# Projection turns, first scores and the head norm placed elsewhere in a two-block transformer kernel

### What does this kernel compute?

```python
def hybrid_layer(...):                      # twice; the second time for the latent rows only
    shift, scale, gate = jnp.split(mod_lat[:, None, :], 3, axis=-1)   # mod = silu(c) @ w_mod + b_mod
    h_lat = rms_norm(x, norm_g) * (1.0 + scale) + shift
    qc, kvc, kr, dq, dk, dv, sq, sk, sv, z, gm = split_cols(h @ w_in)
    ya = dense_attend(...)                                            # r = 0
    yb = diff_post(diff_attend(dq, dk, dv, lam), subln, lam_init)     # r = 1
    yc = swa_latent(...)                                              # r = 2
    x = x + gate * merge_branches((ya, yb, yc), z, gm, w_branch, w_out)

def diff_post(o, subln, lam_init):          # the head norm: per row and head, over 128 columns
    return (rms_norm(o, subln) * (1.0 - lam_init)).reshape(b, n, DIFF_HEADS * DIFF_V)

def merge_branches(ys, z, gm, w_branch, w_out):
    for r, y in enumerate(ys):
        terms.append(jax.nn.sigmoid(gr) * ((y * jax.nn.silu(zr)) @ w_branch[r]))
    return (terms[0] + terms[1] + terms[2]) @ w_out

def second_block(x, ...):
    for i in range(4):                      # mixers a, b, c, a
        x = x + mixer(rms_norm(x, norm_gain[i]))
```

### What was edited?

- The modulation unit (1, 3), of the second layer, moves from the first layer's third branch to behind the second layer's norm.
- In a unit of four chunks TensorE turns the projection of the unit before ahead of the last chunk, and not behind it; the other two engines read those turned tiles before this unit's own results.
- The first two scores of r = 1 and r = 2 are computed behind the first chunk of the last value projection, and not ahead of it.
- The squares of the head norm go to the place of the turned queries and are taken and reduced by tile, all but the last tile's ahead of the attention's last steps. Y is not scaled in a pass of its own: the gating of r = 1 multiplies by the norm's factor, head by head. The second map's combination of one attention item becomes a function, and the last item's comes at the end of the step with the scores.
- In the second block the turned halves of x are read with two more chunks of weights prepared behind them, ahead of the norm; the first halves are turned one chunk later.

```diff
@@ -183,6 +183,7 @@
             modulation_due()
         else:
             steps.append(("norm", l, ALL_TILES))
+            mod(1, 3)
             mod(1, 4)
         steps.append(("turn_h", l))
@@ -223,7 +224,7 @@
                 gemm("gm", ("gm", l, r, j), qt, ("h", l), w_in, D, OFF_GM + D * r + 512 * j, 512, j=j)
             if r == 2:
                 steps.append(("gates", l, (0, 1) if l == 0 else (1,)))
-            if l == 0:
+            if l == 0 and r < 2:
                 mod(1, 1 + r)
             for j in range(2):
                 if r == 2 and j == 1:
@@ -248,10 +249,15 @@
         for j in range(2):
             if j:
                 steps.append(("attend_first", l, 1, qt))
-            gemm("value", ("dv", l, j), ALL_TILES, ("h", l), w_in, D, OFF_DV + 512 * j, 512, j=j)
+            gemm("value", ("dv", l, j), ALL_TILES, ("h", l), w_in, D, OFF_DV + 512 * j, 512, j=j,
+                 head=(l, 1, qt) if j else None)
             if pend:
                 with_turn(pend.pop(0))
-        steps.append(("attend", l, 1, qt))
+        scored = len(qt) * HEADS[1]
+        steps.append(("attend", l, 1, qt, FIRST, scored))
+        steps.append(("head_squares", l, qt[:-1]))
+        steps.append(("attend", l, 1, qt, scored))
+        steps.append(("head_squares", l, qt[-1:]))
         steps.append(("head_norm", l, qt))
         finish(1)
@@ -260,7 +266,8 @@
             pend.append(gemm("rope", ("sq", l, j), qt, ("h", l), w_in, D, OFF_SQ + 512 * j, 512, j=j, name="sq"))
             with_turn(pend.pop(0))
         steps.append(("attend_first", l, 2, qt))
-        gemm("value", ("sv", l), ALL_TILES, ("h", l), w_in, D, OFF_SKV + SKV, SKV, j=0)
+        gemm("value", ("sv", l), ALL_TILES, ("h", l), w_in, D, OFF_SKV + SKV, SKV, j=0,
+             head=(l, 2, qt))
         with_turn(pend.pop(0))
         steps.append(("attend", l, 2, qt))
         finish(2)
@@ -523,6 +530,12 @@
         before_norm = {before[1].key for before, step in zip(busy, busy[1:]) if before[0] == "gemm" and
                        step[0] in ("norm", "mla_norm")}
+        def turns_inside(u):
+
+            return len(u.chunks) >= 4
+
+        first_unit = {0: ("av", 0, 0), 1: ("bqk", 0, 0, 0), 2: ("cx", 0), 3: ("av", 3, 0)}
+
         def stage_free(eng, key):
             n = stage_no[key]
@@ -584,6 +597,10 @@
         def halves(a):
             return a.rearrange("p (a c) -> p a c", a=2)
+
+        def squares(t):
+
+            return QT[:, :, P * t:P * t + P]
         def items(l, r, qt):
             return [(t, h) for t in qt for h in range(HEADS[r])]
@@ -762,6 +779,11 @@
                 for n, (src, k0, kt, col, width) in enumerate(u.chunks):
                     while late and late[0][0] <= n:
                         turn(*late.pop(0)[1])
+                    if u.more.get("head") and n == 1:
+                        l, r, qt = u.more["head"]
+                        attend(l, r, qt, 0, FIRST)
+                    if turned and turns_inside(u) and n == len(u.chunks) - 1:
+                        turn_qk(turned)
                     if u.more.get("tail") and n in (1, 2):
                         l, r, qt = u.more["tail"]
                         done = len(items(l, r, qt))
@@ -796,7 +818,7 @@
                                 S.same("w_used", c, f"bank{b}_filled")
                         elif t == u.tiles[-1]:
                             mm.then_inc(*S.up("w_used", c))
-                if turned:
+                if turned and not turns_inside(u):
                     turn_qk(turned)
             def turn(key, parts, pool="turn", after=()):
@@ -836,7 +858,7 @@
                 turn_late(1, pieces[4:8])
             def turn_h2(i, half):
-                turn_late(1, [(("turn", "h2", i, k // 2),
+                turn_late(1 if half else 2, [(("turn", "h2", i, k // 2),
                                [(X[:, t, P * kk:P * kk + P], 256 * (kk - k) + P * (t - 2))
                                 for kk in (k, k + 1) for t in LAT_TILES], "turn4",
                                [("x_updated", (1 + i, t, half))
@@ -872,7 +894,8 @@
                     once(S.emptied(({0: ("ukv", l, h // 2), 1: ("dv", l, h // 4), 2: ("sv", l)}[r], kt)))
             def attend_first(l, r, qt):
-                attend(l, r, qt, 0, FIRST)
+                if r == 0:
+                    attend(l, r, qt, 0, FIRST)
             def attend(l, r, qt, start=FIRST, stop=None):
                 todo = items(l, r, qt)
@@ -1135,6 +1162,10 @@
             def gemm(u, turned):
                 if u.key in before_attention:
                     load_table(ACT.Exp)
+                if turned and turns_inside(u):
+                    prepare(u.last + PART_SLOTS - 1)
+                    turn_qk(turned)
+                    turned = None
                 prepare(u.last + PART_SLOTS)
                 for n, t in enumerate(u.tiles):
                     take_out(u, t)
@@ -1230,9 +1261,6 @@
                                              **x_scale(u, t)).then_inc(*S.up("spare_written", key))
                     elif u.kind == "gm":
                         j = u.more["j"]
-                        if u.key[2] == 1:
-
-                            act.wait_ge(*S.at("head_squares_read", u.key[1]))
                         nc.scalar.activation(G[:, t, 512 * j:512 * j + 512], src[:, :],
                                              ACT.Sigmoid).then_inc(*S.empties(key))
                     elif u.kind == "a_v":
@@ -1344,6 +1372,8 @@
                         last = nc.scalar.activation(HH[:, k + q, 0:256], ps(key)[:, 256 * q:256 * q + 256],
                                                     ACT.Identity, scale=VCOL[:, col:col + 1])
                     last.then_inc(*S.up("turned_high", key))
+                if half:
+                    prepare(by_key[first_unit[i]].first + 2 + PART_SLOTS)
             def mla_norm(l, part, tiles):
                 unit, cols, at = C_PART[part]
@@ -1423,19 +1453,19 @@
                 slot = n % PT_SLOTS
                 nc.scalar.copy(PTS[:, 512 * slot:512 * slot + nk], ps(key)[:, 0:nk]).then_inc(*S.empties(key))
-            def head_norm(l, qt):
-
-                prepare(by_key[("z", l, 1, 0)].first + 2 + PART_SLOTS)
-                act.wait_ge(*S.filled(("o", l, 1, qt[-1], 1)))
-                load_table(ACT.Sqrt)
-                for t in qt:
+            def head_squares(l, tiles):
+                for t in tiles:
                     for g in range(2):
                         act.wait_ge(*S.emptied(("o", l, 1, t, g)))
-                    last = nc.scalar.activation(G[:, t, :], Y[:, t, :], ACT.Square)
-                    last.then_inc(*S.up("head_squares", (l, t)))
+                    nc.scalar.activation(squares(t), Y[:, t, :].rearrange("p (h f) -> p h f", h=DH),
+                                         ACT.Square).then_inc(*S.up("head_squares", (l, t)))
+
+            def head_norm(l, qt):
+                load_table(ACT.Sqrt)
                 act.wait_ge(*S.at("head_variance", l))
                 nc.scalar.activation(STAT[:, 1, 8 * qt[0]:32], STAT[:, 1, 8 * qt[0]:32],
                                      ACT.Sqrt).then_inc(*S.up("head_deviation", l))
+                prepare(by_key[("z", l, 1, 0)].first + 2 + PART_SLOTS)
             def turn_y(l, r, qt):
                 a = P * qt[0]
@@ -1664,7 +1699,14 @@
                         else:
                             y = U[:, t - 2, cols]
                             name, k2 = "wide_gated", (u.more["i"], t, j)
-                        v.tensor_tensor(y, y, sg, ALU.mult).then_inc(*S.up("spare_read", key))
+                        if kind == "z" and u.more["r"] == 1:
+                            for q in range(4):
+                                f, h = slice(P * q, P * q + P), 8 * t + 4 * j + q
+                                ins = v.scalar_tensor_tensor(out=y[:, f], in0=y[:, f], scalar=STAT[:, 2, h:h + 1],
+                                                             in1=sg[:, f], op0=ALU.mult, op1=ALU.mult)
+                        else:
+                            ins = v.tensor_tensor(y, y, sg, ALU.mult)
+                        ins.then_inc(*S.up("spare_read", key))
                         S.same(name, k2, "spare_read")
                     elif kind == "branch":
                         l, r = u.more["l"], u.more["r"]
@@ -1958,21 +2002,8 @@
                                 link(mx)
                                 mx = v.tensor_tensor(NM[:, i % 8, 0:1], NM[:, i % 8, 0:1], NSINK[:, l, h:h + 1], ALU.min)
                             mx.then_inc(*S.up("neg_max", key))
-                    if r == 1 and 1 <= i <= len(todo):
-
-                        t, h = todo[i - 1]
-                        nk = P * len(key_tiles(t))
-                        c = CC[:, (i - 1) % 4, :]
-                        dve.wait_ge(*S.emptied(("s", l, r, t, h, 1)))
-                        dve.wait_ge(*S.emptied(("s", l, r, t, h, 0)))
```

(45 more changed lines are left out.)

### Where does the old version spend its time?

The page is one execution under the profiler, slowest core; times in us unless marked ns, Lnnn a source line. Parts: engine busy times, 40 slices in busy tenths (PEclk is TensorE's granted clock), DMA queues, the critical chain, the costliest instruction groups (busy, mean ns, idle before and its releaser), DMA issues.

```text
span 2548.8 us, 33350 instructions
## 1 busy us (share of the span) xinstructions
PE 2443.8 (96%) x12709; PEld 2015.2 (79%) x12709; DVE 1503.2 (59%) x2482; ACT 1239.9 (49%) x2323; POOL 23.4 (1%) x43
## 2 busy tenths in 40 slices
PE   5999999899999999899999999999999998999999
PEld 2978787777788887687877888878888887888787
DVE  5563334574448644665646667665769846556565
ACT  5652322563227433464425546555456555554643
POOL 1000000000000000000000000000000000000000
PEclk8999999999999999999999999999999999999999
DMA  7412332112321133342631441556555561655554
GB/s 221 126 59 77 123 124 83 50 59 77 113 83 43 50 91 116 105 144 79 190 91 50 133 144 39 169 183 194 162 168 181 190 191 42 197 179 175 181 171 135
DMA packets 164673, 317.86 MB, mean 125 GB/s; under 512 B 10314, under 2 KB 22516, under 8 KB 164004
## 3 DMA queue, kind: packets, MB, share of 16 engines
q1 hardware_dynamic: 161812, 303.75, 38.0%
q0 software_dynamic: 2704, 11.98, 1.6%
HBM read 312.55 MB, written 3.15 MB: 124 GB/s over the span
## 4 chain that ended last, share of the span: by engine, by line
PE 84%; DVE 9%; ACT 4%; issue 2%; DMA 1%; SPq 1%; ACTq 0%; DVEq 0%
PE bank L790 23%; PE bank L792 23%; PE bank L791 23%; PE bank L809 6%; PE bank L925 5%; DVE neg_max L1956 2%; DVE w_low_part L1579 2%; PE bank L887 1%; ACT w_high_part L1123 1%; PE bank L898 1%; DMA w_raw<-in_w_mod_dram 1%; PE bank L983 1%; SPq L623 0%; PE bank L1050 0%; PE bank L904 0%
## 5 line engine op out<-in xcount | busy, mean ns | idle before, releaser
L1579 DVE TENSOR_TENSOR w_low_part<-w_raw,w_high_part 128x1024 fp32r<-128x1024 f32 (+3 forms) x592 | 692.5, 1189 | 651.4 <-ACT w_high_part L1123 649.2
L1123 ACT ACTIVATE w_high_part<-w_raw 128x1024 fp32r<-128x1024 f32 (+3 forms) x592 | 602.5, 1032 | 799.5 <-PE bank L792 782.0
L790 PE MATMUL bank<-w_high_part,h_high 128*128 128x512 f32 (+3 forms) x2128 | 819.3, 385 | 24.8 <-DVE w_low_part L1579 7.4
L792 PE MATMUL bank<-w_high_part,h_low 128*128 128x512 f32 (+3 forms) x2128 | 809.5, 380 | 0.0
L791 PE MATMUL bank<-w_low_part,h_high 128*128 128x512 f32 (+3 forms) x2128 | 808.8, 380 | 0.0
L790 PEld LDWEIGHTS bank<-w_high_part,h_high 128*128 128x128 f32 x2128 | 402.2, 189 | 107.3 <-DVE w_low_part L1579 16.4
L792 PEld LDWEIGHTS bank<-w_high_part,h_low 128*128 128x128 f32 x2128 | 401.9, 189 | 75.2
L791 PEld LDWEIGHTS bank<-w_low_part,h_high 128*128 128x128 f32 x2128 | 402.6, 189 | 71.5
L1406 ACT ACTIVATE stage<-bank,neg_max 128x512 f32<-128x512 f32 (+1 forms) x240 | 147.3, 616 | 117.6 <-DVE neg_max L1956 62.6
L809 PE MATMUL bank<-ident,stage 128*128 128x128 f32 (+1 forms) x1112 | 168.9, 279 | 11.3 <-ACT probs_turned L1526 2.6
L809 PEld LDWEIGHTS bank<-ident,stage 128*128 128x128 f32 (+1 forms) x1112 | 128.2, 140 | 63.8 <-issue 43.9
(11 more groups left out here) (281 smaller groups left out, 2468.7 us busy)
## 6 DMA issues: line engine op xcount, KB each, us to landing
w_raw<-in_w_in_dram SPq DMA_DIRECT2D x160, 512.0 KB, 3.5
w_raw<-in_a_w_in_dram SPq DMA_DIRECT2D x96, 512.0 KB, 4.3
w_raw<-in_b_w_in_dram SPq DMA_DIRECT2D x80, 512.0 KB, 4.7
w_raw<-in_w_mod_dram SPq DMA_DIRECT2D x48, 512.0 KB, 4.4
w_raw<-in_w_branch_dram SPq DMA_DIRECT2D x48, 512.0 KB, 4.5
w_raw<-in_a_w_out_dram SPq DMA_DIRECT2D x32, 512.0 KB, 4.5
w_raw<-in_c_w_in_dram SPq DMA_DIRECT2D x32, 512.0 KB, 3.9
w_raw<-in_w_out_dram SPq DMA_DIRECT2D x16, 512.0 KB, 3.9
```

The source lines that it names most:

```text
L790: pe.matmul(o, high, wh, start=(k == 0), stop=False)
L792: mm = pe.matmul(o, low, wh, start=False, stop=(k == u.kt - 1))
L1123: nc.scalar.activation(WH[:, c % PART_SLOTS, 0:kt, 0:width], RAW[:, c % RAW_SLOTS, 0:kt, 0:width], ACT.Copy).then_inc(*S.up("w_high", c))
L1579: v.tensor_tensor(WL[:, s, 0:kt, 0:width], RAW[:, r, 0:kt, 0:width], WH[:, s, 0:kt, 0:width].bitcast(F32), ALU.subtract).then_inc(*S.up("w ...
```

### What were the times without the change?

| what | value |
|---|---|
| median of 3 runs | 2550.55 us |
| the profiled execution's own time | 2550.87 us |
| its span | 2548.8 us |
| mean granted clock of TensorE | 0.989 |
| TensorE (PE) busy | 2443.8 us, 96% |
| VectorE (DVE) busy | 1503.2 us, 59% |
| ScalarE (ACT) busy | 1239.9 us, 49% |
| share of the chain that ended last | PE 84%, DVE 9%, ACT 4% |
| splitting one chunk on VectorE (L1579), x592 | mean 1.189 us |
| matmuls of a modulation unit (L787, L788), in the timeline | one begins every 0.23 us |

### What happened to the run time?

Run time went down by 1.3%.

| | before | after |
|---|---|---|
| median, us (4 runs each) | 2549.79 (2548.02 to 2552.26) | 2516.97 (2515.79 to 2517.53) |
| span of the profiled execution, us | 2548.8 | 2515.1 |
| TensorE busy, us | 2443.8 | 2434.9 |
| mean granted clock | 0.989 | 0.992 |

The ratio is 0.987, interval 0.9853 to 0.9887: faster by 1.3%, 32.8 us. The forecast was 2535, with a range down to 2522.

The account below looks back on a forecast made before the run. TensorE was taken to bound the kernel, so only its idle time and lowered clock could be won. The terms -5.3 - 2 - 5 - 6 + 2.5 summed to -15.8 us, giving 2535 us, range 2522 to 2549.

Parts of the forecast that it names:

- TensorE bounds the kernel: Whole kernel: TensorE is busy 2443.8 of 2548.8 us, so the change is worth only the idle time and lowered clock removed.
- The head norm's wait of 5.3 us: After the first layer's second attention, TensorE's wait for the gate projection's banks should go: -5.3 us, about -2 by clock.
- Chunks prepared ahead of the second block's norms: Second block: weight chunks prepared early should remove one wait of over 1 us in each of four layers: -5 us.
- The modulation unit moved to the norm: Second layer's norm: the moved unit costs about 8 us, less about 5.5 saved at its old place: +2.5 us net.
- Turns inside the units and first scores inside the projection: Attention projections: hides part of the waits for banks (7.3 us) and keys (2.5 us), and shorter ones: -6 us.
- The way to a slower time: Second layer's start held 12 us or more, banks emptied 0.5 us late in some 25 units: near 2560 us; slower 0.08.

### Why was the prediction wrong: one term of its sum was a quarter of its size?

The forecast was 2535 us, 15.8 us faster, in the range 2522 to 2549; measured 2516.97, 32.8 us faster. The main cause of the gain is the place of the transposes of queries and keys: ahead of a unit's last chunk of matmuls instead of behind it. On one chip, with that alone put on top of a kernel that had every other part but the placements, the time fell from 2539.85 to 2515.01 us, by 24.8.

- TensorE bounds the kernel, so the change is worth the idle time and lowered clock that it removes. This was right: 24.8 us of the 33.7 by which the spans differ are idle time, and about 8 are clock.
- The head norm's wait of 5.3 us goes, and 2 us of clock with it. This was right: in the first layer that stage, from the first gate unit to the next projection (gm), became 7.3 us shorter (in the second layer 0.3 longer), and the kernel with the head norm's part alone took 2541.4 us beside 2548.46, 7.1 us less (ratio 0.9968). VectorE does no less work: it multiplies a head of 128 columns in 0.347 us, four of them where one multiplication of 512 took 0.69, and lost four passes of 1.22 in the first layer. What changed is the order: between the attention's end and the first reading of the gate unit's banks one tile's reduction of 1.22 us is left, where reductions of 4.98 us and scalings of 5.00 us stood.
- Chunks prepared ahead of the second block's norms: forecast 5 us, and the second block became 3.5 us shorter. The waits of 1.6 us at the start of three of its layers became 0.7, where the forecast took away all of them; these starts are 2.7 us shorter in all, and a kernel without the early chunks has them as long as before. The rest, at the start of the block's first layer, isn't shown to be theirs: the wait of 2.0 us there was 1.0 after the change and 0.6 in that kernel.
- The modulation unit moved to the norm: forecast a net loss of 2.5 us (8 lost, 5.5 saved); the traces have 7.6 lost in the norm's stage, 1.2 of it returned by the next, and 4.9 saved, a net loss of 1.5. With the unit put back the kernel's ratio to before was 0.9876, with it moved 0.987: too small to be measured.
- Turns inside the units and first scores inside the projection, forecast at 6 us "as some of it returns elsewhere": this is the step that failed. The four stages that they act on, from the query or key projections to the gate unit of r = 1 and r = 2 in the two layers, became 9.8, 7.4, 7.3 and 0.9 us shorter, 25.4 in sum, and the time without both placements was 24.8 us longer than with the turns alone moved. Three things were missed. The forecast named two rows of waits (7.3 and 2.5 us) "and shorter ones of that kind", and put all of it at less than these two. But eight rows stood for the same stops: with those for the queries (1.7, 1.1), the second layer's keys (2.2), the values (1.2) and two short ones of the transposes, some 17 us, and all but 0.8 went. The forecast put a price on the clock at the head norm but not here; the two stages behind the waiting scores of r = 1, and that of r = 2 in the first layer, had stretches of low clock (0.98 over 85.7 us, for one) that are at full clock after. And little came back: the reading of the turned tiles, 0.98 us a tile, went under matmuls. In the first layer's query, key and value units of r = 1 VectorE was busy 44% of the time and ScalarE 30%; twelve units of the second block that now turn inside too, with VectorE busy 91% of the time, gained nothing (141.4 us before, 141.5 after). Only the first layer's r = 0 paid: its last modulation unit turns queries inside too, and from there to the gate unit it took 57.9 us, not 56.9, with a new wait of 1.0 us for turned queries. A kernel that turned those at the unit's end took 56.9.
- The prediction also took turns and scores for one thing. With the scores alone moved the kernel took 2534.98 us, 4.9 less than the 2539.85 with neither placement; with the turns alone 2515.01. On top of the turns the scores' move gives nothing that the runs show (0.987 against 0.9872).
- The way to a slower time did not happen. The moved modulation unit held the second layer's start by 7.6 us in that stage, not 12 or more; and of turns that delay the emptying of banks in some 25 units nothing shows: the waits for the banks that rope reads fell from 7.3 to 0.6 us.

Some of the 25.4 us are left unnamed: idle time explains 16.5 and the lower clock at most 5. The rest is spread over the stops: a key unit whose idle time was 1.2 us became 1.8 us shorter. A matmul of 512 columns lasts 0.39 us in the trace while the next begins after 0.23, so each stop may also cost this overlap; that is an estimate from the trace, and no run took it apart.

### What carries over to other kernels?

When the busiest engine ends a stage with work whose results others must read back before it can go on, put that work ahead of its last independent block: here this alone was worth 1%, in stops of about 1 to 2.6 us, and it made the other way of covering the same stop worthless. To size such a change, sum the idle time of the stage by its windows, not by the one row of waits that names the cause, since one stop is spread over many rows, and leave out what belongs to other work (of 32.7 us idle in the four stages 16.2 stayed, all of it from the last value projection on, where the attention runs); then add what the clock costs in the stage behind it. And a change that leaves an engine's work as it is can still remove its whole cost, if it takes the work out from between a result and the bank that waits to be emptied.

### What did the runs show of the hardware that was not expected?

Gaps far shorter than the head norm's were followed by the lower clock. Before the change two gaps of 1.17 and 1.34 us, with 0.6 us of scores between them, were followed by matmuls that began 0.43 us apart (1.2 GHz, against 0.23 at 2.4 GHz), though TensorE had worked without a pause for 19.7 us before them.

It isn't certain to follow. Ahead of the first scores of r = 2 in the first layer the kernel before and the kernel with the head norm's part alone both wait 1.66 us behind the same work. These are 16 us around it, the first of the kernel before, the second of the other:

```profile
753.50:769.50 16.00, 13.41 (x98) 12.22 (x97) 8.63 (x18) 7.70 (x17) 0.00 (x0) 1.00 0.12 34
```

```profile
746.00:762.00 16.00, 14.34 (x93) 13.14 (x93) 8.35 (x18) 7.43 (x17) 0.00 (x0) 0.89 0.12 35
```

The clock is 1.00 in one and 0.89 in the other, although the first has a further wait of 0.92 us in this stretch. So the clock's part of such a gain has a size that one profiled run gives only roughly; three of these stages that are rid of their gaps were at full clock in each of the profiled runs with all turns inside.
